# A two-layer decoder trunk: the eleventh FFN unit's product turned by VectorE and transfers, and two output slabs' tiles reordered

**Profiler page.** The page is one execution under the profiler, slowest core; times in us unless marked ns, Lnnn a source line. Parts: engine busy times, 40 slices in busy tenths (PEclk is TensorE's granted clock), DMA queues, the critical chain, the costliest instruction groups (busy, mean ns, idle before and its releaser), DMA issues.

```text
span 891.1 us, 11345 instructions
## 1 busy us (share of the span) xinstructions
PE 883.0 (99%) x4130; PEld 739.0 (83%) x4130; DVE 566.5 (64%) x595; ACT 420.8 (47%) x470; POOL 55.6 (6%) x60
## 2 busy tenths in 40 slices
PE   9999999999999999999999999999999999999997
PEld 8888888889888888888888888888899888888885
DVE  5865565578967756556477556555778666656643
ACT  7644443358744635345345444343663445434432
POOL 1000000406710000000000000000010000000000
PEclk9999999999999999999999999999999999999999
DMA  8987566545254975776639756746575368675721
GB/s 285 294 271 241 178 220 236 177 142 192 70 188 129 300 233 178 243 239 218 208 99 298 258 183 216 240 164 189 168 283 164 120 192 273 216 239 165 240 90 48
DMA packets 149933, 180.18 MB, mean 202 GB/s; under 512 B 7885, under 2 KB 134377, under 8 KB 149896
## 3 DMA queue, kind: packets, MB, share of 16 engines
q1 hardware_dynamic: 149880, 179.67, 61.7%
q10 hardware_dynamic: 16, 0.00, 0.0%
HBM read 168.11 MB, written 1.05 MB: 190 GB/s over the span
## 4 chain that ended last, share of the span: by engine, by line
PE 96%; issue 1%; POOL 1%; ACT 1%; DVE 0%; POOLq 0%; ACTq 0%
PE ga L1246 10%; PE ub L1246 10%; PE ga L1248 10%; PE ub L1248 10%; PE ga L1247 10%; PE ub L1247 10%; PE acc L1246 10%; PE acc L1248 10%; PE acc L1247 10%; PE tp L1308 1%; PE ga L1432 1%; POOL w_lo L509 1%; PE ga L1521 0%; PE tp L1614 0%; DVE w_lo L858 0%
## 5 line engine op out<-in xcount | busy, mean ns | idle before, releaser
L858 DVE TENSOR_TENSOR w_lo<-raw,w_hi 128x2048 fp32r<-128x2048 f32 x147 | 333.4, 2291 | 75.0 <-ACT w_hi L549 73.0
L549 ACT ACTIVATE w_hi<-raw 128x2048 fp32r<-128x2048 f32 x151 | 284.2, 1907 | 21.8 <-DMA raw<-in_ffn_w_in_dram 12.7
L1246 PE MATMUL acc<-w_hi,act_hi 128*128 128x512 f32 x416 | 163.8, 394 | 0.0
L1248 PE MATMUL acc<-w_hi,act_lo 128*128 128x512 f32 x416 | 162.0, 390 | 0.0
L1247 PE MATMUL acc<-w_lo,act_hi 128*128 128x512 f32 x416 | 161.9, 389 | 0.0
L1246 PE MATMUL ga<-w_hi,xn_hi 128*128 128x512 f32 x384 | 150.7, 393 | 0.0
L1246 PE MATMUL ub<-w_hi,xn_hi 128*128 128x512 f32 x384 | 149.5, 389 | 0.0
L1248 PE MATMUL ga<-w_hi,xn_lo 128*128 128x512 f32 x384 | 149.5, 389 | 0.0
L1247 PE MATMUL ga<-w_lo,xn_hi 128*128 128x512 f32 x384 | 149.5, 389 | 0.0
L1248 PE MATMUL ub<-w_hi,xn_lo 128*128 128x512 f32 x384 | 149.5, 389 | 0.0
L1247 PE MATMUL ub<-w_lo,xn_hi 128*128 128x512 f32 x384 | 149.4, 389 | 0.0
(11 more groups left out here) (160 smaller groups left out, 654.4 us busy)
## 6 DMA issues: line engine op xcount, KB each, us to landing
raw<-in_ffn_w_in_dram SPq DMA_DIRECT2D x172, 512.0 KB, 5.1
raw<-in_ffn_w_out_dram SPq DMA_DIRECT2D x88, 512.0 KB, 4.1
xs<-xs SPq DMA_DIRECT2D x160, 64.0 KB, 2.1
raw<-in_sgu_w_in_dram SPq DMA_DIRECT2D x16, 512.0 KB, 4.8
raw<-in_ab_w_in_dram SPq DMA_DIRECT2D x12, 512.0 KB, 5.1
raw<-in_ab_w_out_dram SPq DMA_DIRECT2D x8, 512.0 KB, 3.8
raw<-in_sgu_w_out_dram SPq DMA_DIRECT2D x8, 512.0 KB, 5.7
raw<-in_ffn_w_in_dram SPq DMA_DIRECT2D x8, 256.0 KB, 5.2
```

Of the source, the lines that this page charges most:

```text
L549: act.activation(w_hi[:, n % RING, :], raw[:, n % RAW, :], ACT.Copy).then_inc(hi_split, 1)
L858: dve.tensor_tensor(w_lo[:, n % RING, :], raw[:, n % RAW, :], w_hi[:, n % RING, :].bitcast(F32), ALU.subtract).then_inc(lo_split, 1)
L1246: pe.matmul(dst, s_hi, m_hi, start=start, stop=False)
L1248: return pe.matmul(dst, s_lo, m_hi, start=False, stop=stop)
```

**Old kernel.**

| what | value |
|---|---|
| time, median of 3 runs | 893.14 us (893.04 to 893.53) |
| the profiled execution: its own time, its span | 892.8 us, 891.1 us |
| TensorE matmuls | busy 883.0 us, 99% of the span |
| VectorE | busy 566.5 us, 64% |
| ScalarE | busy 420.8 us, 47% |
| DMA queue of the loads | 61.7% of 16 engines' span |
| chain that ended last | TensorE 96%, "issue" 1%, GpSimd 1%, ScalarE 1% |
| granted TensorE clock, mean | 0.998 |

**Reference program.**

```python
def swiglu_ffn(x, w_in, w_out):
    gate, up = jnp.split(x @ w_in, 2, axis=-1)        # w_in: 1024 x 5632
    return (jax.nn.silu(gate) * up) @ w_out           # w_out: 2816 x 1024

for i in range(2):
    x = x + 0.5 * swiglu_ffn(rms_norm(x, ffn1_norm[i]), ffn1_w_in[i], ffn1_w_out[i])
    xn = rms_norm(x, mix_norm[i])
    x = x + (pool_conv_mixer(xn, ...) if i % 2 == 0 else sgu_mixer(xn, ...))
    x = x + 0.5 * swiglu_ffn(rms_norm(x, ffn2_norm[i]), ffn2_w_in[i], ffn2_w_out[i])
return rms_norm(x, final_norm)
```

**Change tried.** In the four FFN stages the eleventh unit's product goes the way of the ten others: VectorE's block transpose, four transfers, ScalarE's copy and VectorE's subtraction. The four transposes on TensorE are gone, with their semaphore. In TensorE's order the second tile of the ninth output slab (`out8`, t = 1) now stands ahead of the first tile of the eleventh (`out8 + 2`, t = 0). The loads of the next stage's first two slabs are issued ahead of the last four transfers, and what followed them (the gain, the next slabs) comes behind these transfers. ScalarE's split of the next stage's first slab stands between the two gates of the eleventh unit, and its and VectorE's splits of both slabs stand ahead of the last hidden parts.

```diff
@@ sync: loads and transfers @@
-                    to_turn(d + TURNS)
+                    to_turn(d + STEPS - 1)
+                    if k + 1 < len(stages):
+                        first_loads(k + 1)
+                    to_turn(d + STEPS)
...
@@ scalar, end of an FFN stage @@
                     hidden_hi(1, n, d + s)
                     split_to(n + 4)
-                    for t in range(TT):
-                        gate_rows(t, n, r + s, f + s, ACT.Silu, scaled=late)
-                    last_hi(e // STEPS + 1)
+                    gate_rows(0, n, r + s, f + s, ACT.Silu, scaled=late)
+                    split_to(n + 5)
+                    gate_rows(1, n, r + s, f + s, ACT.Silu, scaled=late)
                     split_to(n + 6)
+                    hidden_hi(2, None, d + STEPS)
...
@@ vector, end of an FFN stage @@
                     for t in range(TT):
                         product_rows(t, g + 2 * s, scaled=late)
-                    last_lo(e + s)
+                        to_blocks(t, f + s)
                     split_to(n + 6)
+                    hidden_lo(2, e + s)
...
@@ tensor, end of an FFN stage @@
                     slab_out(out8, 0, 0, False, False)
-                    pe.wait_ge(ga_free, f + STEPS)
-                    pe.wait_ge(ub_free, f + STEPS)
-                    if k == 0:
-
-                        pe.wait_ge(small_free, small["columns"] + 1)
-                    turned()
                     slab_ready(out8 + 1)
                     pe.wait_ge(h_done, e + STEPS - 1)
                     slab_out(out8 + 1, 0, 2, False, False)
+                    slab_out(out8, 1, 0, False, False).then_inc(slab_used, 1)
                     slab_ready(out8 + 2)
                     pe.wait_ge(h_done, e + STEPS)
                     slab_out(out8 + 2, 0, 4, False, True).then_inc(first_out, 1)
-                    slab_out(out8, 1, 0, False, False).then_inc(slab_used, 1)
                     slab_out(out8 + 1, 1, 2, False, False).then_inc(slab_used, 1)
```

More of the change, by code:

```diff
@@ L184, in gain_count @@
             return 16 * (k // 2 + k % 2)
-        TURNS = STEPS - 1
         Q = 32
@@ L233, in hybrid_trunk @@
         turn_landed = sem("turn_landed")
-        hidden_full = sem("hidden_full")
         ga_free = sem("ga_free")
@@ L354, in load_quarters, with first_loads @@
                             .then_inc(landed, 16)
+            gate, a_in = POOL_CH + CONV_CH, POOL_CH
+            def first_loads(k):
+                kind, w_in = stages[k][0:2]
+                for j in range(2):
+                    if kind == "ffn":
+                        load_rows(base[k] + j, w_in, j, pair(0, FF))
+                    elif kind == "mix0":
+                        load_rows(base[k] + j, ab_w_in[0], j, pair(gate, a_in - gate))
+                    else:
+                        load_rows(base[k] + j, sgu_w_in[0], j, pair(D, WIDTH))
             for k, (kind, w_in, w_out, _) in enumerate(stages):
-                b, d = base[k], ffn0[k] // STEPS * TURNS
+                b, d = base[k], ffn0[k]
                 if kind == "ffn":
@@ L365, in _ @@
                         load_quarters(1, w_in, 1, pair(0, FF))
-                    else:
-                        load_rows(b, w_in, 0, pair(0, FF))
-                        load_rows(b + 1, w_in, 1, pair(0, FF))
+                    elif stages[k - 1][0] != "ffn":
+                        first_loads(k)
                     for a in range(2):
@@ L410, in _ @@
                         load_out(n + s - STEPS + 5, w_out, slice(2 * s, 2 * s + 2))
-                    to_turn(d + TURNS)
+                    to_turn(d + STEPS - 1)
+                    if k + 1 < len(stages):
+                        first_loads(k + 1)
+                    to_turn(d + STEPS)
                 elif kind == "mix0":
[L413 to L416, removed]
+                    for j, c in enumerate((gate + WIDTH, a_in + WIDTH)):
                         load_in(b + 2 + j, ab_w_in[0], c)
@@ L422, in _ @@
                 else:
-                    for j in range(2):
-                        for a in range(2):
-                            load_rows(b + 2 * j + a, sgu_w_in[0], a, pair(D + j * WIDE, WIDTH))
+                    for a in range(2):
+                        load_rows(b + 2 + a, sgu_w_in[0], a, pair(D + WIDE, WIDTH))
                     for j in range(4):
@@ L667, in hidden_hi @@
             def hidden_hi(slot, n, d, i=None):
-                act.wait_ge(slab_used, at(n, RING, i))
+                if n is not None:
+                    act.wait_ge(slab_used, at(n, RING, i))
                 act.wait_ge(turn_landed, at(64 * d, 128, i))
                 act.activation(by_quarters(act_hi, slot), turn, ACT.Copy).then_inc(h_hi_done, 1)
[L674 to L678, removed]
             for k, (kind, *_) in enumerate(stages):
@@ L695, in _ @@
                         gate_rows(1, b, r, f, ACT.Silu)
-                    d = e // STEPS * TURNS
+                    d = e
                     split_to(b + 5)
@@ L1013, in product, with product_rows @@
                 dve.tensor_tensor(out, ub[:, :, :], sgh[:, 0, :, :], ALU.mult).then_inc(ub_free, 1)
-            def product_rows(t, g, turned=0, i=None, scaled=False):
-                if turned and t == 0:
-                    dve.wait_ge(hidden_full, turned)
+            def product_rows(t, g, i=None, scaled=False):
                 dve.wait_ge(gated, at(g + t + 1, 4, i))
@@ L1043, in hidden_lo @@
                                   ALU.subtract).then_inc(h_done, 1)
[L1045 to L1049, removed]
             def shares():
@@ L1074, in _ @@
                     if k:
-                        product_rows(0, g, e // STEPS)
+                        product_rows(0, g)
                         to_blocks(0, f)
@@ L1080, in _ @@
                     split_to(b + 5)
-                    dve.wait_ge(blocks_ready, TT * (e // STEPS * TURNS + 1))
+                    dve.wait_ge(blocks_ready, TT * (e + 1))
                     for t in range(TT):
@@ L1093, in _ @@
                             for t in range(TT):
-                                product_rows(t, g + 2 * s, 0, i, late)
+                                product_rows(t, g + 2 * s, i, late)
                                 to_blocks(t, f + s, i)
@@ L1377, in unit @@
                 rows_in(n + 1, 1, 1).then_inc(slab_used, 1)
[L1379 to L1385, removed]
             def hidden(k, f):
```

**After the run.**

| | before | after |
|---|---|---|
| time, median of 10 runs each | 893.01 us (892.37 to 893.57) | 895.38 us (894.84 to 896.15) |
| span of the profiled execution | 891.1 us | 893.8 us |
| TensorE matmuls, count | 4130 | 4114 |
| VectorE busy | 566.5 us | 571.2 us |

The account below looks back on a forecast made before the run. TensorE, busy 99% of the span, was taken to bound the kernel. From 893.14 us, less 1.76 for removed transposes, plus 3.0 for three gaps, it forecast 894.4 us, range 891.6 to 896.2.

Parts of the forecast that it names:

- the mechanism that the forecast names: Ahead of three next stages: first half of the output rows complete one slab product later, norm later, TensorE waits, 3.0 us.
- the removed transposes: On TensorE in four FFN stages: four turnings of the eleventh unit taken off, 0.44 us each, 1.76 us in all.
- the product's new route: Eleventh unit's product: VectorE hands over the low part at 180.7, TensorE asks only at 182.2, so it stays hidden.
- the hiding rests on the reordering: End of each FFN stage: three slab products, some 2.8 us each, stand ahead of TensorE's request for the hidden product.
- the reordering opens a gap: Ahead of three next stages: output complete at 184.9, not 182.5; VectorE begins the norm about 1.1 us later.
- each gap is 1.0 us: TensorE's next-stage opening: low part moves to 192.1, first product could come at 191.1; three stages cost 3.0 us.
- its rival: Four transfers meet slab loads, land 2 us late per stage, TensorE waits 0.5 us: 896.4 us; slower by over 0.2%: 0.28.
- the last stage only gains: Last FFN stage: no norm of a next stage follows, so no gap there, only the gain from the removed turnings.

**Why the prediction was right in direction and short by a microsecond.**

The main cause of the slowdown: the change makes TensorE wait three times for the norm of the next stage. The first tile's output is complete one slab product (2.72 us) later in TensorE's order. With the transposes gone that is 2.25 us later in time. The norm starts only 0.85 us later, for in the kernel before VectorE's splits held it until 183.82, 1.4 us behind its input (an estimate: 184.68 less 2.25 is 182.43). Behind this start stands a split of 2.3 us in VectorE's order, between the norm's scale and its low part. It stood there before too, and with the earlier norm it made no gap. Now TensorE lost 1.17, 1.59 and 1.18 us there. With this split moved into VectorE's idle time before the norm (and its slab loaded earlier for it) the kernel took 891.50 us instead of 895.38, and had no such wait.

The forecast was 894.4 us, with a chance of 0.62 that the time stays within 0.2% and 0.28 that it is slower by more. Measured is the less likely of these, slower by 0.25%, by the mechanism that the forecast names. Its steps one by one:

- That the removed transposes give 0.44 us in each of four stages, 1.76 us: right, and a little small. By the starts of the matmuls each is worth 0.46 to 0.48 us. With all gaps closed the kernel ended 1.6 us under the one before (893.08 to 891.50).
- That the product's new route (VectorE's blocks, four transfers, ScalarE's copy, VectorE's low part) stays hidden, by 1.5 us: right in three of four stages, with less to spare. The copy behind the transfers came at 179.54 where 179.5 was forecast, and the low part was done at 180.89, but TensorE asked at about 181.7, not at 182.2. The forecast took a slab product as 2.8 us, and it takes 2.72. In the run with the old order of the slabs TensorE was held at this product behind a start at 178.70; one step of 0.23 and one slab product of 2.72 us on is 181.65. In stage 3 the product came too late once, and TensorE lost 0.23 us: one of the four transfers took 1.68 us to issue and the others about 0.6. With the gain and the third slab loaded ahead of these transfers, one of the four again took 1.14 us there, and TensorE lost nothing. The cause of the slow issue stays open.
- That the hiding rests on the reordering: this was implied and is shown. With the old order put back, TensorE waited for the product in all four stages and the kernel took 899.07 us.
- That the reordering opens a gap ahead of three stages, by a later norm: right, and the bulk of the slowdown: 3.5 of the 4.17 us that TensorE lost, beside the 0.23 us above and 0.4 us from the order of the loads, below. With the reordering alone, and TensorE turning the product as before, the kernel took 896.86 us against 892.83.
- That each gap is 1.0 us, 3.0 us together: this is the term that missed. Measured are 3.94 us. One part is a reading error. The slack (how long the low part was ready before TensorE took it) was read against the chain of waits of the kernel before, where TensorE's first product stands at 191.51; the low part ends at 191.03, so the slack seemed to be 0.48 us. But TensorE's own timeline has that matmul's start at 191.34:

```profile
191.34 0.39 PE L1246 MATMUL ga<-w_hi,xn_hi 128*128 128x512 f32 x1
```

  The chain gives a matmul only the last 0.23 us of its record: 191.51 and 0.23 is 191.74, and the record, 0.39 us long, ends at 191.73. So the slack was 0.31 us. The Trainium skill, page "Perfetto Trace Analysis", section "Tensor Engine Instruction", says that the profiler estimates a matmul's end and does not observe it. The 0.17 us between the two views hang on that modelled end, so the recorded start is the safer edge to measure a slack from; no run here shows how far the estimate is off. The other part is the hand-over: the first product began at 192.02, 0.15 us after the low part's end. So the gap is 0.84 us of later norm and 0.49 us of earlier TensorE, less 0.31 us of slack, plus 0.15 us: 1.17 us. The forecast had 1.1, 0.44 and 0.48 us here and no hand-over. It put the norm a quarter of a microsecond too late, in part again from slab products of 2.8 us, and that error hid most of the others. That the first and third gap came within 0.2 us of the forecast is in part luck.
- The loads had no term in the sum, only a place in its rival: four transfers that meet the loads and land 2 us late in every stage, for 896.4 us. That did not come; only in stage 3 did TensorE wait for the product. But the loads cost something elsewhere. The third slab of the next stage was put behind the last transfers in the queue of issues, and behind a gain of 512 KB. In stage 2 it was landed only at 445.75; ScalarE's copy waited 0.69 us for it and the low part's split 0.33 us, which made this gap 1.59 and not 1.17 us. With gain and slab put ahead again the three gaps were equal, 1.18 us each (the kernel took 895.18 us, which the times alone do not tell from 895.38). Why the slab came too late in stage 2 and not in the two others, which have the same order, is not shown. The Trainium skill, page "DMA: Bandwidth & Descriptors", section "Anatomy of one DMA — SWDGE (gpsimd) path", says that DMA engines do not wait on semaphores and that the issuing sequencer does. The timeline of SyncE, which issues these loads, agrees. It begins the four transfers at 433.69, when VectorE's transpose has ended at 433.66, and issues the gain and the loads behind them in order:

```profile
433.69 2.50 SPq L317 DMA_DIRECT2D xs<-xs  x4
436.30 0.53 SPq L326 DMA_DIRECT2D gain<-in_ffn_norm_dram  x1
436.87 14.10 SPq L285 DMA_DIRECT2D raw<-in_ffn_w_in_dram  x8
```

- That the last stage only gains: right. TensorE has no new gap there, and of the 3.2 us by which it was behind when stage 5 began, 2.7 us are left at the end of the span.

The forecast of 894.4 us was 1.0 us short. The gaps were 4.17 us and not 3.0, the late product in stage 3 among them: 1.2 us. The sum started from 893.14 us where ten runs have 893.01, which takes 0.1 us off again. The rest is the spread of the runs.

**What to carry to other kernels.**

When the last products of a stage are reordered to hide one wait, look at who starts on the first complete output: each product moved ahead of it takes its length from the slack of the next stage's opening, less the time by which the helper engine was held up there anyway (here 2.72 us of product, less the transposes' 0.47 and 1.4 us of such holding, became 0.85 us of later norm). Before moving work off the bottleneck, count what the helper engine has in its queue between that output and the value that the bottleneck needs next, and put independent work (here a weight split) into the helper's idle time ahead of it, not inside the chain. Moving such work later instead is not free where it also releases a load buffer: with the split behind the norms the three gaps were gone, but a crowded load opened one of 1.66 us in the second mixer, and the kernel took 892.89 us.

**What the runs showed of the hardware.**

- A wait of TensorE costs more than the view of the waits says. It reported 1.00 or 1.01 us where the starts of matmuls show 1.17 or 1.18 us lost, in each of the six equal gaps of two kernels (the kernel before with the reordering alone, and the changed kernel with gain and third slab loaded ahead). Laid beside the kernel before, all later starts moved by about 1.25 us per gap, as the step right behind a gap is 0.30 us and not 0.23. Loss is better read from the distance of starts.
- The issue of one SBUF transfer on SyncE's queue, 0.55 to 0.61 us as a rule, took 1.68, 1.40 and 1.32 us in three of 176 cases of the changed kernel. In the 4 us around each (616 to 620, 732 to 736, 760 to 764 us) the queue named "instruction" moved a packet; in 433 to 438 us, with issues of at most 0.61 us, it moved none. That the one causes the other is not shown.
- A load took longer behind crowded ones, and this reached TensorE. With a weight split of VectorE moved behind the norms, and a load with it, the loads of the second mixer ran at the full share of the 16 DMA engines (103.6% by the profile, 339 GB/s in 640 to 655 us, against 271 GB/s in the kernel before). Half a slab that landed 4.6 us behind its issue before took 6.99 us, and TensorE lost 1.66 us.
